# Four token-number buffers, an earlier activation transpose, 95 units and another split of the weight casts in an eight-core decoder layer

### What does this kernel compute?

```python
def moe_ffn(h, w_router, b_router, w_up, b_up, w_down, b_down):
    ...
    top_val, top_idx = lax.top_k(logits, TOP_K)          # TOP_K = 4
    gates = jax.nn.softmax(top_val, axis=-1)
    ...
    def expert_block(args):
        xb, e = args                                     # rows of one expert
        hc = xb @ w_up[e] + b_up[e]                      # D = 1024 -> 2048
        g = jnp.minimum(hc[:, :D_FF], SWIGLU_LIMIT)
        lin = jnp.clip(hc[:, D_FF:], -SWIGLU_LIMIT, SWIGLU_LIMIT)
        act = (lin + 1.0) * g * jax.nn.sigmoid(SWIGLU_ALPHA * g)
        return act @ w_down[e] + b_down[e]               # 1024 -> 1024
    ...
    y_rows = y_rows * row_gate[:, None].astype(y_rows.dtype)
    y = jax.ops.segment_sum(y_rows, row_tok, num_segments=N + 1)[:N]
...
    x = x + g2 * moe_ffn(h2, ...)
```

### Which lines change?

`tok` gets four buffers and waits for the scatter of unit t - 4. The eight transposes of the activation of unit t - 1 leave the head of `down` and stand on TensorE between the gate half and the linear half of unit t; ScalarE empties them ahead of the sigmoid of t, where it did so behind it and behind the eviction of the rows. The phase runs over NL = (2048 x 4 + 32 x 127) // 128 = 95 units. In the recurrent stage a cast is issued at every second step up to step 48 (24 casts) in place of 64 (32), and each of the 8 heads of attention issues 9 casts in place of 8.

```diff
@@ -19,6 +19,7 @@
 NU = 96
+NL = (T * 4 + NE * 127) // 128
...
-                    if t < N and t % 2 == 1:
+                    if t < 48 and t % 2 == 1:
                         cast_weights(e, t // 2)
...
-                    for i in range(8):
-                        cast_weights(e, 32 + hd * 8 + i)
+                    for i in range(9):
+                        cast_weights(e, 24 + hd * 9 + i)
...
-            tok = [AR.get(I32, [1]) for _ in range(2)]
+            tok = [AR.get(I32, [1]) for _ in range(4)]
...
-                        e.indirect_dma_start(out=out_d[:, :], out_offset=bass.IndirectOffsetOnAxis(ap=tok[(t - 1) % 2][:, 0:1], axis=0),
+                        e.indirect_dma_start(out=out_d[:, :], out_offset=bass.IndirectOffsetOnAxis(ap=tok[(t - 1) % 4][:, 0:1], axis=0),
                                              in_=yy, in_offset=None, compute_op=ALU.add).then_inc(*acc_out.tick(t - 1))
...
-                def down(t):
+                def a_transposes(t):
                     e.wait_ge(*V.at("act", t))
                     if t >= 1:
                         e.wait_ge(*A.at("aT", t - 1))
                     for k in range(8):
                         m = e.transpose(pbt[1][:, k * 128:(k + 1) * 128], ac[:, k:D:8], ident_bf)
                     m.then_inc(*P.tick("aT", t))
+
+                def down(t):
                     e.wait_ge(*A.at("aT", t))
...
                     m.then_inc(*P.tick("g", t))
                     if t >= 1:
+                        a_transposes(t - 1)
+                    if t >= 1:
                         e.wait_ge(*V.at("l", t - 1))
...
-                down(NU - 1)
+                a_transposes(NL - 1)
+                down(NL - 1)
...
                 x_evict(0)
-                for t in range(NU):
+                for t in range(NL):
+                    if t >= 1:
+                        a_evict(t - 1)
                     e.wait_ge(*V.at("gm", t))
                     if t >= 1:
                         e.wait_ge(*V.at("gs", t - 1))
                     e.activation(out=sg, in_=gg, func=AF.Sigmoid, scale=1.702).then_inc(*A.tick("sg", t))
-                    if t + 1 < NU:
+                    if t + 1 < NL:
                         x_evict(t + 1)
-                    if t >= 1:
-                        a_evict(t - 1)
-                a_evict(NU - 1)
+                a_evict(NL - 1)
...
-                for t in range(NU):
+                for t in range(NL):
                     tail = tails[t % 3]
                     e.wait_ge(*xr_in[t % 3].at(t))
-                    if t >= 2:
-                        e.wait_ge(*acc_out.at(t - 2))
-                    e.tensor_copy(out=tok[t % 2], in_=tail[:, 0:1].bitcast(I32))
+                    if t >= 4:
+                        e.wait_ge(*acc_out.at(t - 4))
+                    e.tensor_copy(out=tok[t % 4], in_=tail[:, 0:1].bitcast(I32))
...
-                y(NU - 1)
+                y(NL - 1)
```

More of the change, by code:

```diff
@@ L1423, in pool @@
                 down_weights(2)
-                for t in range(NU + 1):
-                    if t < NU and t + 2 < NU:
+                for t in range(NL + 1):
+                    if t < NL and t + 2 < NL:
                         if t >= 1:
@@ L1429, in pool @@
                         rows(t + 2)
-                    if t + 3 < NU:
+                    if t + 3 < NL:
                         e.wait_ge(*P.at("up", t))
@@ L1435, in pool @@
                     if t >= 1:
-                        if t + 2 < NU:
+                        if t + 2 < NL:
                             e.wait_ge(*P.at("down", t - 1))
@@ L1441, in pool @@
                             e.wait_ge(*acc_out.at(t - 2))
-                        e.indirect_dma_start(out=out_d[:, :], out_offset=bass.IndirectOffsetOnAxis(ap=tok[(t - 1) % 2][:, 0:1], axis=0),
+                        e.indirect_dma_start(out=out_d[:, :], out_offset=bass.IndirectOffsetOnAxis(ap=tok[(t - 1) % 4][:, 0:1], axis=0),
                                              in_=yy, in_offset=None, compute_op=ALU.add).then_inc(*acc_out.tick(t - 1))
-                e.wait_ge(*acc_out.at(NU - 1))
+                e.wait_ge(*acc_out.at(NL - 1))
             def pe(e):
```

### Where does the old version spend its time?

How to read it: one execution, slowest core, us unless ns; L and a number is a source line. 1 busy time by engine, 2 the same in 40 slices (tenths; PEclk the granted TensorE clock), 3 DMA queues, 4 the chain that set the end, 5 groups by cost and what they waited for, 6 DMA issues and landing times.

```text
span 6152.8 us, 54799 instructions; the slowest of 8 cores (6111.6 to 6152.8 us)
## 1 busy us (share of the span) xinstructions
PE 3724.8 (61%) x16467; PEld 1607.3 (26%) x16467; DVE 2071.2 (34%) x3629; ACT 1713.5 (28%) x2899; POOL 1138.1 (18%) x1037
## 2 busy tenths in 40 slices
PE   5443343365877967878778744456565665655665
PEld 5311111122323223233232322222222222322322
DVE  1353353343223133132231333323333333333333
ACT  2554453312433434434333111011111111111111
POOL 0142242200000000000000033322223222322321
PEclk9766666686977878878788966678788887878887
DMA  5782353309983663853701112466354544444434
GB/s 174 174 110 58 64 104 65 55 4 105 111 104 49 91 68 57 105 55 61 115 1 26 46 70 89 158 222 201 107 166 146 166 135 138 118 133 146 107 109 130
DMA packets 139994, 637.14 MB, mean 104 GB/s; under 512 B 66976, under 2 KB 79648, under 8 KB 120128
## 3 DMA queue, kind: packets, MB, share of 16 engines
q0 software_dynamic: 123280, 593.90, 46.0%
q1 hardware_dynamic: 12048, 27.16, 1.4%
q10 hardware_dynamic: 4384, 12.58, 0.7%
HBM read 1232.49 MB, written 280.24 MB: 246 GB/s over the span
## 4 chain that ended last, share of the span: by engine, by line
PE 38%; DVE 18%; DMA 15%; issue 12%; ACT 8%; POOL 6%; DVEq 1%; another core or an unknown queue 0%; ACTq 0%; POOLq 0%; SPq 0%
DMA out<-arena 12%; PE py L1468 9%; PE pl L898 5%; PE pg L849 4%; PE pg L846 3%; PE py L900 3%; PE py L820 2%; DVE arena L1540 2%; PE pg L628 2%; PE pl L632 2%; DVE arena L1548 2%; DVE arena L1544 2%; DVE arena L536 1%; POOL arena L585 1%; POOL arena L587 1%
## 5 line engine op out<-in xcount | busy, mean ns | idle before, releaser
L1468 PE MATMUL py<-arena 128*128 128x512 bf16 x1536 | 533.9, 524 | 840.1 <-DVE arena L1548 803.6
L954 ACT ACTIVATE arena<-pg 128x512 bf16<-128x512 f32 (+1 forms) x832 | 472.9, 572 | 634.4 <-PE pg L849 451.1
L1511 ACT ACTIVATE arena<-arena 128x1024 f32<-128x1024 f32 x96 | 101.4, 1057 | 1846.1 <-DVE arena L1542 1846.1
L1468 PEld LDWEIGHTS py<-arena 128*128 128x128 bf16 x1536 | 187.5, 127 | 1152.4 <-issue 1101.2
L1015 DVE RECIPROCAL arena<-py 128x512 f32<-128x512 f32 x32 | 107.4, 3357 | 949.1 <-PE py L900 949.1
L898 PE MATMUL pl<-arena 128*128 128x512 bf16 (+1 forms) x832 | 341.3, 410 | 44.7 <-ACT arena L954 40.9
L1479 PE MATMUL pg<-arena 128*128 128x512 bf16 x1536 | 351.2, 382 | 20.7 <-DMA arena<-wupb_scr,widx_sb 20.7
L846 PE MATMUL pg<-arena 128*128 128x512 bf16 (+1 forms) x832 | 344.8, 414 | 30.5 <-ACT arena L954 21.7
L1485 PE MATMUL pl<-arena 128*128 128x512 bf16 x1536 | 347.2, 379 | 0.0
L900 PE MATMUL py<-arena 128*128 128x512 bf16 (+1 forms) x832 | 340.5, 409 | 0.0
L783 POOL DMA_DIRECT2D arena<-w_in x24 | 21.4, 904 | 1705.1 <-PE pg L797 1509.4
(11 more groups left out here) (304 smaller groups left out, 6456.6 us busy)
## 6 DMA issues: line engine op xcount, KB each, us to landing
wupb_scr<-w_up POOLq DMA_DIRECT2D x64, 2048.0 KB, 68.0
wdnb_scr<-w_down POOLq DMA_DIRECT2D x32, 2048.0 KB, 68.6
arena<-ada_w POOLq DMA_DIRECT2D x16, 1024.0 KB, 7.4
arena<-x_own SPq DMA_DIRECT2D x24, 512.0 KB, 4.6
arena<-w_in POOLq DMA_DIRECT2D x8, 1024.0 KB, 16.6
out<-arena POOLq DMA_DIRECT2D x16, 512.0 KB, 2.9
arena<-w_in POOLq DMA_DIRECT2D x24, 256.0 KB, 8.7
arena<-ada_w ACTq DMA_DIRECT2D x2, 2048.0 KB, 12.7
```

What stands on the lines that cost most here:

```text
L954: e.activation(out=pT[ci % 3][:, 0:nq], in_=pb[ci % 2][:, 0:nq], func=AF.Exp, scale=SCALE).then_inc(*A.tick("exp", n))
L1468: m = e.matmul(py[:, nb * 512:(nb + 1) * 512], lhsT=aT[:, k, :], rhs=wd(t, k, nb * 512), start=(k == 0), stop=(k == 7))
```

### How long did it take before?

| | before |
|---|---|
| runs | 6163.0, 6180.3, 6275.1 us; median 6180.3 |
| the profiled execution: time, span of the slowest core | 6154.4 us, 6152.8 us |
| spans of the eight cores | 6111.6 to 6152.8 us |
| mean granted TensorE clock of each core | 0.773 to 0.776 |
| busy share of the span: PE, DVE, ACT, POOL | 61%, 34%, 28%, 18% |
| chain that ended last: PE, DVE, DMA, issue, ACT | 38%, 18%, 15%, 12%, 8% |
| of it the transfer `out<-arena` | 12% |
| expert phase, from its first row load to the end of the span | about 3952 to 6153 us |
| the 64 casts of `w_up`, issue to landing, median | 68.0 us |
| PE L797 (projections of attention) idle for `w_in` | 80.4 us |

### What was predicted before the run?

A loop through the scatter bounded the expert phase; then TensorE, with late landings, at 14.3 us a unit. 95 units plus 60 us start-up give 1,420 for 2,200 us, 780 less; with casts, 5415 us, 8 in 10 between 5290 and 5590.

### What happened to the run time?

Change in run time: -13.0%.

| | before | changed |
|---|---|---|
| median of 10 runs | 6191.6 us | 5437.2 us |
| lowest and highest | 6163.0, 6275.1 us | 5359.6, 5554.4 us |
| ratio of comparable runs, 95% interval | | 0.870 [0.865, 0.876] |
| expert phase on core 3, first row load to end of span | 3952 to 6153 us, 22.9 us a unit | 3923 to 5327 us, 14.8 us a unit |

The time fell by 13%. The gain lies in the expert phase, which lasts 1404 us on core 3 in place of 2201 (1335 to 1415 us on cores 0 to 3, in place of 2187 to 2214). That it begins at 3923 us in place of 3952 says little, as the start lies anywhere between 3911 and 3952 us on the eight cores of before.

What follows compares the result with a forecast made beforehand.

Steps and rivals of the forecast that it cites:

- A loop through the scatter bounds a unit, and no engine does: Expert phase: each unit's token copy waits for a landed scatter; 723.9 us in 81 units, 8.9 us a unit, to go.
- The two waits are one gap seen from two engines, not a sum: Expert phase: VectorE's 723.9 us wait for the scatter and TensorE's 685.1 us wait before `py` are the same gap.
- Then TensorE bounds a unit at 11.7 to 12.4 us, with the down projection `py` as fast as the gate half `pg`: Expert unit after the change: three matmul groups at 3.5 us, two transpose sets at about 0.6; 12.4 us with hand-overs.
- Late landings bring it to 14.3 us a unit: Expert phase: transfers over 0.8 busy, so weights, rows and scatters come late at times; a unit put at 14.3 us.
- a scatter loop of near 14 or more: Expert unit: shorter loop that stays, `yy` to scatter to `yy`, 1.3 + 0.8 + 6.1 us, near 14 where landing is late.
- a unit's transfers were reckoned at 10.4 us: Expert phase: transfers need 0.47 x 22.3 = 10.4 us a unit, so over 0.8 busy at the new pace.
- The expert phase takes 1420 us: Expert phase: 95 units and 60 us of start-up take 1,420 us in place of 2,200, 780 us less.
- The ninth cast a head delays the second head's weights by some 20 us: Attention: the ninth cast a head may delay the second head's weights by some 20 us.

### Why was the prediction right?

The forecast was 5415 us, between 5290 and 5590; measured were 5437 us against 6192 before, over comparable runs a ratio of 0.870 [0.865, 0.876]. The main cause of the 13%: before, VectorE began each unit with a copy into one of two token-number buffers and had to wait there until the scatter of two units earlier had landed (844 us over the phase), so that scatter, activation, down projection and the next scaled result stood one behind the other in one loop of 22.3 us a unit. With the four buffers alone the kernel took 5491 and 5540 us, beside runs of before of 6153 to 6176 us: 650 of the 800 us.

- *A loop through the scatter bounds a unit, and no engine does.* Right. Giving only the token numbers more buffers took TensorE's wait for the activation from 804 to 90 us without touching TensorE's order: its gap was the shadow of VectorE's.
- *The two waits are one gap seen from two engines, not a sum.* Right, and the runs show how the parts overlap: the buffers alone bring some 650 us, the transposes alone some 370 (5788 and 5807 us), both some 800. The transposes take the down projection out of the old loop; once the loop is broken, they save at most the 2.0 us a unit in which TensorE waited for ScalarE to empty them, and the kernel some 150 us.
- *Then TensorE bounds a unit at 11.7 to 12.4 us, with the down projection `py` as fast as the gate half `pg`.* Right where nothing comes late, if a little too long: 11.35 us a unit, as each group of 16 matmuls takes 3.45 us from its start to the next, and 3.62 us busy for `py` in place of 5.5. The granted clock of the phase rose from 0.81 to 0.93, and to 1.00 where the weights' loads were taken away. "TensorE: Matmul & The Clock Gate" of the Trainium skill, section "What's actually happening", says that the clock has two levels and goes by how busy the array has lately been. The traces agree: `py` took 5.49 us behind a pause of 6.8 us before the change, and takes 3.62 us where TensorE works without a pause.
- *Late landings bring it to 14.3 us a unit.* Within the phase 14.0 was measured, and with the loads of expert weights left out behind the first three units 11.3, so the cause stands. The figure itself was put between TensorE's 12.4 us and a scatter loop of near 14 or more, and not added up; that it came within 0.3 us is in part luck. One of its grounds was too small: a unit's transfers were reckoned at 10.4 us and take 11.5 (0.82 of 14.0). Which transfers come late was named too widely. Weights, rows and scatters were listed; TensorE waited 10 us in the whole phase for the up-projection weights, but VectorE 384 us for scatters and TensorE 217 us for rows. The weights are asked for more than two units ahead of their use, the rows some 11 us ahead, and the scaled result has one buffer: these two had too little slack. "DMA: Bandwidth & Descriptors" of the Trainium skill, section "SWDGE vs HWDGE vs iDMA", says that GpSimd's transfers have a single queue; the profile agrees, with 593 of 636 MB in one software queue. No run here moved a transfer to another queue, so whether the queue makes them late isn't shown.
- *The expert phase takes 1420 us.* 1404 us on core 3, and 1335 to 1415 on cores 0 to 3.
- *The ninth cast a head delays the second head's weights by some 20 us, and the sum adds some 15 us for the casts (6180 less 780 is 5400).* The delay is there: these weights land up to 94 us after their issue, and up to 73 with the old split of the casts put back (32 in the recurrent stage, 8 a head). The cost is not, and this is the one step that missed: TensorE first uses them some 73 us after they have landed. The wait of 80 us for such weights, which stands in the profile of before, is for the first head's, ahead of all casts, and is 76 to 82 us with either split. With the old split the kernel took 5364 us where the changed one takes 5366 us.

The 96th unit wasn't tried by itself; at 14.8 us a unit it is an estimated 0.3% of the time.

### What carries over to other kernels?

Look at what the first wait of an in-order stream protects: here two 4-byte columns a partition, reused too early, put a transfer of 6 to 15 us into the loop of every unit, and more copies of them were worth 650 us. Two long waits on two engines in the same loop are to be counted once; how much each remedy brings depends on which comes first. After such a loop is broken the transfers come denser, so ask next which of them has the least slack ahead of its reader, and expect that and not TensorE's sum to set the rest. A transfer that lands later costs nothing by itself: look first for who uses it and when, as with the second head's weights here, which landed 21 us later and were still 73 us early.

### What did the runs show of the hardware?

- A scatter of 128 rows of 4 KB that adds to what is there took 6.6 to 6.9 us from issue to landing in the median before, and 15.4 us at most. At the changed kernel's pace (read on cores 4 to 7, in the run with the old split of the casts) it took 7.4 to 7.7 and at most 24.9 us, and without the weights' loads 6.2 to 6.6 and at most 7.9. What grows is the longest and hardly the median. The share of the transfers doesn't tell it: it was 0.47 both before and without the weights' loads.
- GpSimd's issue of the bias gather took 2.02 us in the median before and 1.00 us after (core 3). In before it began in most units beside VectorE's work on SBUF, as here in the trace of before:

```profile
5020.90 1.22 DVE L1548 TENSOR_TENSOR arena<-arena 128x1024 f32<-128x1024 f32 x1
5020.97 2.02 POOL L1406 DMA_INDIRECT arena<-b_up,bidx_sb  x1 [4.61 <-DVE arena L1544]
```

In the changed kernel it begins most often at another moment. Without the weights' loads it begins beside such an operation again, and takes 2.03 us in the median. "SBUF — State Buffer" of the Trainium skill, section "SBUF: two separate sides", says that VectorE and GpSimd share a pair of ports that one of them holds for a whole instruction. The doubled issue agrees with that, but no run isolated it, and it cost nothing that shows: this issue was waited for by no engine.
